# A decoder layer step on eight cores: ScalarE scales x, reads of Q between the gated units, sample scores and layer norm sums further back in the order

### What does this kernel compute?

```python
q, k, v, a, g = split(rmsnorm(x, norm_mix_g) @ w_in)        # 768, 768, 768, 256, 256
u   = a * sigmoid(g)                                         # gated unit
att = dilated_attention(q, k, v, rpb_table)                  # (128,1), (512,4), (2048,16)
c   = silu(layernorm(causal_dwconv(u, conv_w, conv_b)))      # 31 taps, 256 channels
x   = x + concat([att, c]) @ w_out
mk, mv = rmsnorm(mem, norm_mem_g) @ w_xk, rmsnorm(mem, norm_mem_g) @ w_xv
x   = x + cross_attend(rmsnorm(x, norm_x_g), mk, mv, w_xq, w_xo)
h   = rmsnorm(x, norm_ffn_g)
x   = x + (silu(h @ w_gate) * (h @ w_up)) @ w_down
y   = rmsnorm(x, norm_final_g)
```

### Which lines change?

The product of x and the gain moves from one GpSimd operation to eight of ScalarE, one for each tile of 128 channels. VectorE reads the four Q slices after the first gated unit and ahead of the second. TensorE does the sample scores of a chunk behind the transposes of the probabilities; GpSimd makes the low part of K1 ahead of the first bias. ScalarE reads the transposed probabilities ahead of the memory's root, and makes the last two softmaxes ahead of its read of memory slice 1. The two sums of the layer norm (L1, L2) each come one step later on TensorE, VectorE and ScalarE follow, and four more of the convolution's 124 operations go ahead of the last pair's scores.

```diff
--- before.py
+++ after.py
@@ -162,11 +162,15 @@
         names += [("VT", c - 1, i) for i in range(2)]
         if c >= 2:
             names.append(("PV", c - 2))
-        names += [("S", c - 1, h, i) for i in range(2) for h in range(2)] + [("SS", c - 1)]
+        names += [("S", c - 1, h, i) for i in range(2) for h in range(2)]
+        if c == PAIRS:
+            names.append(("SS", c - 1))
+        names += [("PT", c - 1, h, i) for h in range(2) for i in range(2)]
+        if c < PAIRS:
+            names.append(("SS", c - 1))
         if c == 3:
             names.append(("NM",))
-        names += [("PT", c - 1, h, i) for h in range(2) for i in range(2)]
-    names += [("SPT", i) for i in range(3)] + [("L1",), ("PV", PAIRS - 1), ("L2",), ("SPV",), ("SOT",)]
+    names += [("SPT", i) for i in range(3)] + [("PV", PAIRS - 1), ("L1",), ("SPV",), ("L2",), ("SOT",)]
     names += [("N", 0)]
     names += [("X", 0), ("X", 1), ("X", 2), ("X", 3), ("XS",)]
     names += [("XST",), ("XPT", 0), ("XPT", 1), ("XAS",), ("XA", 0), ("XA", 1), ("XAT",)]
@@ -415,7 +419,7 @@
                     sp.wait_ge(*pair_used(BEFORE[n]))
                 elif n in IN_X:
 
-                    sp.wait_ge(xg_made, 1)
+                    sp.wait_ge(xg_made, KC)
                     sp.wait_ge(h_lo, KC)
                     sp.wait_ge(squared, KC)
                 elif n >= LATE_PAIR:
@@ -570,14 +574,6 @@
             for t, name in ((g_tab, "g_scratch"), (e_tab, "e_scratch"), (o_tab, "o_scratch")):
                 pool.dma_start(A[name], t[:, :]).then_inc(tabs_stored, 16)
 
-            pool.wait_ge(vec_in, 16)
-            for k in range(KC):
-                pool.wait_ge(x_in[k], 16)
-
-            pool.wait_ge(h_lo, KC)
-            pool.tensor_tensor(xg[:, :, :], x_all[:, :, 0:OT], vec[:, V_MIX:V_MIX + KC].unsqueeze(2).broadcast_to([P, KC, OT]),
-                               ALU.mult).then_inc(xg_made, 1)
-
             pool.wait_ge(tabs_stored, 48)
 
             def load_strip(head):
@@ -644,8 +640,8 @@
 
             pool.wait_ge(squared, KC)
             load_keys(0)
+            low_part(pool, lo_by_pool, ("K", 1))
             build_bias(0, 0)
-            low_part(pool, lo_by_pool, ("K", 1))
             build_bias(0, 1)
             load_keys(1)
             for c in range(1, PAIRS):
@@ -779,7 +775,7 @@
             split_slice(("G", 0), h, [(0, GLU_COLS)])
             split_slice(("A", 1), h, [(0, GLU_COLS)])
             split_slice(("G", 1), h, [(0, GLU_COLS)])
-            pe.wait_ge(xg_made, 1)
+            pe.wait_ge(xg_made, KC)
             for j in range(4):
                 dense_slice(("Q", j), xg)
 
@@ -853,11 +849,11 @@
                 if c == 1:
                     for j in range(4, PAIRS):
                         dense_slice(("Q", j), xg)
+                turn_p(c - 1, 0)
+                turn_p(c - 1, 1)
                 sample_scores(c - 1)
                 if c == 3:
                     memory_sums()
-                turn_p(c - 1, 0)
-                turn_p(c - 1, 1)
 
             def memory(j):
                 split_slice(("M", j), m_part, [(0, NM)], (lambda kc: pe.wait_ge(m_lo, kc // 4 + 1)) if j == 0 else None)
@@ -911,10 +907,9 @@
                                         ident[0:SROWS, 0:SROWS])
                 last.then_inc(ready, 1)
             memory(4)
-            ln_sums("L1", yc, (conv_step, 2 + len(CONV)))
             values(c - 1)
             memory(5)
-            ln_sums("L2", ln_t, (ln_act, 1))
+            ln_sums("L1", yc, (conv_step, 2 + len(CONV)))
 
             pe.wait_ge(vs_in, 16)
             pe.wait_ge(sp_turned, 3)
@@ -926,6 +921,7 @@
                     last = pe.matmul(out[rows, 0:2 * P], pT_s[0:n, t, rows], vs[:, t, cols] if t < KT else vs_new[:, cols],
                                      start=t == 0, stop=t == KT)
             last.then_inc(ready, 1)
+            ln_sums("L2", ln_t, (ln_act, 1))
             memory(6)
             pe.wait_ge(s_scaled, 1)
             out, ready = take("SOT")
@@ -1084,8 +1080,15 @@
                     square(k - 2)
             for k in range(4, KC):
                 square(k)
+            def scale_own(k):
+                act.activation(xg[:, k, :], x_all[:, k, 0:OT], ACT.Copy, scale=vec[:, V_MIX + k:V_MIX + k + 1]).then_inc(xg_made, 1)
+
             next_high(("K", 0))
+            for k in range(5):
+                scale_own(k)
             next_high(("V", 0))
+            for k in range(5, KC):
+                scale_own(k)
             next_high(("A", 0))
             for i, (a, n) in enumerate(((0, HALF), (HALF, HALF))):
                 src, done = filled(act, "N1", i)
@@ -1161,10 +1164,10 @@
                 next_high(("V", c))
                 if c == 2:
                     memory_squares()
+                read_turned_p(c - 1, 0)
+                read_turned_p(c - 1, 1)
                 if c == 3:
                     memory_root()
-                read_turned_p(c - 1, 0)
-                read_turned_p(c - 1, 1)
                 if c == 4:
                     act.wait_ge(mn_made, KC)
 
@@ -1193,9 +1196,9 @@
             c = PAIRS
             read_turned_v(c - 1)
             read_values(c - 2)
-            read_memory(1)
             softmax(c - 1, 0)
             softmax(c - 1, 1)
+            read_memory(1)
             read_memory(2)
             act.wait_ge(s_stat, 2)
             act.activation(srow[:, :], srow[:, :], ACT.Exp, bias=sstat[:, 1:2], accum_out=sstat[:, 2:3]).then_inc(s_exp, 1)
@@ -1213,10 +1216,10 @@
                 read_up(act, "SPT", i)
                 act.sem_inc(sp_turned, 1)
             read_memory(4)
+            read_values(PAIRS - 1)
+            read_memory(5)
             act.wait_ge(ln_dve, 2)
             act.activation(ln_t[:, :, :], yc[:, :, :], ACT.Square).then_inc(ln_act, 1)
-            read_values(PAIRS - 1)
-            read_memory(5)
             src, done = filled(act, "L2")
             act.activation(rms[:, 0:OT], src[:, 0:OT], ACT.Sqrt, bias=eps[:, 0:1], scale=1.0 / CW).then_inc(done, 1)
 
@@ -1377,7 +1380,8 @@
             for i, at in enumerate((V_LG, V_LB)):
                 dve.tensor_scalar(half_vec[:, 2 * i:2 * i + 2], vec[:, at:at + 2], 0.5, None, ALU.mult).then_inc(conv_step, 1)
             inv = tok_inv[:, 0:GLU_COLS]
-            for c in range(2):
+
+            def gated_unit(c):
                 src, done = filled(dve, "A", c)
                 if c:
                     dve.wait_ge(u_made, 4)
@@ -1408,8 +1412,10 @@
                 read_up(dve, "Q", j)
                 dve.sem_inc(q_made, 1)
 
+            gated_unit(0)
             for j in range(4):
                 read_q(j)
+            gated_unit(1)
             dve.wait_ge(u_made, 8)
 
             def conv(units):
@@ -1429,7 +1435,7 @@
                            .then_inc(conv_step, 1)
 
             numbered = list(enumerate(CONV))
-            PARTS = [0, 23, 46, 69, 90, 101]
+            PARTS = [0, 23, 46, 69, 90, 105]
 
             def bias_scores(c, hh):
                 dve.wait_ge(bias_made, 2 * c + hh + 1)
@@ -1508,17 +1514,17 @@
             dve.sem_inc(done, 1)
             dve.wait_ge(s_exp, 1)
             dve.reciprocal(sstat[:, 3:4], sstat[:, 2:3]).then_inc(s_stat, 1)
+            src, done = filled(dve, "SPV")
+            dve.wait_ge(s_stat, 3)
+            dve.tensor_scalar(so_nat, src[0:SROWS, 0:2 * P], sstat[:, 3:4], None, ALU.mult).then_inc(s_scaled, 1)
+            dve.wait_ge(s_scaled, 1)
+            dve.sem_inc(done, 1)
             read_up(dve, "L2")
             dve.reciprocal(rms[:, 0:OT], rms[:, 0:OT]).then_inc(ln_dve, 1)
             dve.wait_ge(ln_dve, 3)
             for c in range(2):
                 dve.tensor_tensor(yc[:, c, :], yc[:, c, :], rms[:, 0:OT], ALU.mult).then_inc(ln_dve, 1)
             dve.sem_inc(ln_dve, 1)
-            src, done = filled(dve, "SPV")
-            dve.wait_ge(s_stat, 3)
-            dve.tensor_scalar(so_nat, src[0:SROWS, 0:2 * P], sstat[:, 3:4], None, ALU.mult).then_inc(s_scaled, 1)
-            dve.wait_ge(s_scaled, 1)
-            dve.sem_inc(done, 1)
 
             src, done = filled(dve, "SOT")
             for e in range(2):
```

### Where does the old version spend its time?

One profiled execution on the slowest core, in us unless ns is written; L12 is line 12 of the kernel. 1 busy time (PEld: TensorE's weight loads), 2 busy tenths in 40 slices (PEclk: granted clock), 3 DMA queues, 4 the chain that ended last, 5 costly groups with the idle time before them and its releaser, 6 DMA issues.

```text
span 422.4 us, 7805 instructions; the slowest of 8 cores (417.7 to 422.4 us)
## 1 busy us (share of the span) xinstructions
PE 400.1 (95%) x3095; PEld 375.7 (89%) x3095; DVE 198.0 (47%) x497; ACT 130.2 (31%) x251; POOL 148.0 (35%) x202
## 2 busy tenths in 40 slices
PE   8979679999999999988999999999999999999994
PEld 7969679889889898888798897799999999999993
DVE  3898836666969674665322226312333333320002
ACT  4944203225343443574532404324000000020000
POOL 7961905919191868544244300024000000001220
PEclk9999969999999999999999999999999999999998
DMA  7999885959999699999899898229889899998601
GB/s 217 327 326 256 260 180 145 246 147 288 212 266 178 139 161 233 306 340 315 304 330 325 250 347 300 101 79 292 262 286 285 278 286 282 286 289 284 211 0 53
DMA packets 22171, 102.10 MB, mean 242 GB/s; under 512 B 4732, under 2 KB 7512, under 8 KB 13836
## 3 DMA queue, kind: packets, MB, share of 16 engines
q1 hardware_dynamic: 18576, 85.71, 63.6%
q0 software_dynamic: 3392, 15.85, 17.5%
q10 hardware_dynamic: 168, 0.06, 0.1%
HBM read 91.90 MB, written 14.45 MB: 252 GB/s over the span
## 4 chain that ended last, share of the span: by engine, by line
PE 81%; DVE 10%; ACT 4%; DMA 2%; issue 2%; SPq 1%; DVEq 0%; ACTq 0%
PE bank L737 31%; PE bank L721 24%; PE bank L1037 10%; PE bank L880 5%; PE bank L802 2%; PE bank L821 2%; DVE yc L1428 2%; DMA raw<-w_dram 2%; DVE u_e L1396 2%; DVE tok_inv L1311 2%; PE bank L810 1%; PE bank L926 1%; PE bank L837 1%; PE bank L791 1%; PE bank L1006 1%
## 5 line engine op out<-in xcount | busy, mean ns | idle before, releaser
L737 PEld LDWEIGHTS bank<-xn,raw 128*128 128x128 f32 x832 | 96.5, 190 | 1.0 <-issue 1.0
L737 PE MATMUL bank<-xn,raw 128*128 128x136 f32 x832 | 96.8, 279 | 0.6 <-issue 0.6
L721 PE MATMUL bank<-h,w_hi 128*128 128x356 f32 (+1 forms) x384 | 81.0, 329 | 8.3 <-DVE q_blk L1405 6.4
L681 POOL TENSOR_SCALAR xn<-xT,vec 128x136 f32<-128x136 f32 x24 | 19.0, 793 | 183.6 <-DVEq L1541 183.6
L721 PEld LDWEIGHTS bank<-h,w_hi 128*128 128x128 f32 x384 | 65.5, 192 | 10.2 <-issue 7.8
L392 POOL TENSOR_TENSOR w_lo<-raw,w_hi 128x1024 fp32r<-128x1024 f32 x18 | 43.0, 2389 | 61.0 <-ACT w_hi L1053 60.9
L721 PE MATMUL bank<-h,w_lo 128*128 128x356 f32 (+1 forms) x192 | 49.3, 325 | 0.0
L1053 ACT ACTIVATE w_hi<-raw 128x1024 fp32r<-128x1024 f32 x30 | 31.5, 1054 | 54.0 <-PE bank L721 30.3
L737 PE MATMUL bank<-mixT,raw 128*128 128x136 f32 x352 | 41.6, 279 | 0.0
L737 PEld LDWEIGHTS bank<-mixT,raw 128*128 128x128 f32 x352 | 41.3, 190 | 0.1
L1037 PE MATMUL bank<-gated,raw 128*128 128x136 f32 x352 | 40.9, 279 | 0.0
(11 more groups left out here) (203 smaller groups left out, 549.2 us busy)
## 6 DMA issues: line engine op xcount, KB each, us to landing
raw<-w_dram SPq DMA_DIRECT2D x63, 1024.0 KB, 7.0
ks_T<-ks_dram POOLq DMA_DIRECT2D x5, 768.0 KB, 10.6
out_ks_dram<-ks_T SPq DMA_DIRECT2D x5, 768.0 KB, 9.4
vs<-vs_dram POOLq DMA_DIRECT2D x1, 3840.0 KB, 17.8
out_vcs_dram<-vs SPq DMA_DIRECT2D x5, 768.0 KB, 12.9
strip<-e_scratch_dram POOLq DMA_DIRECT2D x12, 256.0 KB, 8.1
x_all<-x_dram SPq DMA_DIRECT2D x8, 356.0 KB, 9.2
out_ck_dram<-ck_dram SPq DMA_DIRECT2D x3, 768.0 KB
```

The source lines that it names most:

```text
L681: pool.tensor_scalar(xn2[:, k, :], xT[:, k, :], vec[:, gain + k:gain + k + 1], None, ALU.mult)\
L721: last = pe.matmul(out[:, 0:cn], wt[i][:, w], rhs[:, kc, part, c0:c0 + cn], start=kc == 0 and m == 0, stop=kc == KC - 1 and m == 2)
L737: last = pe.matmul(out[:, 0:OT], w[:, kc * P:(kc + 1) * P], rhs[:, kc, 0:OT], start=kc == 0, stop=kc == KC - 1)
```

### How fast was the old version?

| | before |
|---|---|
| median of 3 runs | 425.28 us (424.79 to 425.33) |
| profiled execution, its time | 424.26 us |
| its span on the slowest core (3) | 422.4 us |
| spans of the 8 cores | 417.7 to 422.4 us |
| mean granted clock of the cores | 0.987 to 0.995 |
| TensorE busy | 400.1 us (95%) |
| VectorE, ScalarE, GpSimd busy | 198.0, 130.2, 148.0 us |
| HBM traffic | 252 GB/s over the span |

### What was expected?

TensorE was taken to bound the kernel from input to output projections, busy 400.1 of 422.4 us. Terms 1.9 + 4.4 + 2.4 + 2.7 + 1.1 - 0.5 gave 12.0 us, taken as 11.3: 414.0 us, range 410.5 to 418.5.

### What happened to the run time?

Run time went down by 1.1%.

The changed kernel took 418.94 us (median, 418.52 to 423.12) against 425.08 us for the kernel before, run beside it: a ratio of 0.9885, 95% interval 0.9856 to 0.9913. That is 6.1 us, about half of the 11.3 us that were forecast.

The account below looks back on a forecast made before the run.

Parts of the forecast that it names:

- a gap under 2 us may keep the full clock: At K1, after TensorE's wait: a shorter gap may avoid the granted clock of 0.77, minus 2.4 us on this core.
- The wait for the low part of slice A0: TensorE's first wait, for VectorE's low part beside GpSimd's scaling of x: minus 1.9 us, passed on through the norm sums.
- K1 sooner by 4.4 us: Second wait, for reads freeing the PSUM banks of Q0 and Q1: K1 starts near 50.9 instead of 55.3 us.
- K1 at full clock: K1 slice: 10.3 us at granted clock 0.77, later K slices 7.84; minus 2.4 us, less on cores with higher mean clock.
- The first sample scores and the memory's root: Later TensorE waits: about 0.8 us less at the first sample scores and 0.3 us less at the memory root.
- The last transposes and the sums of the layer norm: Waits of 1.4 us (L1 sums) and 1.3 us (last transposes) go, minus 2.7; L2's chain less hidden, plus 0.5 us.
- the forecast's other terms: Gains of 1.9, 4.4, 2.4 and 2.7 us less 0.5, without the 1.1 us at sample scores and memory root.
- with slack: The two shared weight loads start about 1.4 us later, with slack; no time was charged for it in the sum.

### Why the gain was half of what was forecast

**The main cause.** The change moved the sample scores behind the transposes of the probabilities, and this alone costs 3.0 to 5.3 us. With that one part undone the kernel took 435.21 us against 440.55 for the changed kernel beside it (0.977 of the kernel before against 0.989). With that part alone the kernel before became slower, 427.68 against 424.67 us (1.008, 1.0047 to 1.0113). The scores' unit now falls on the PSUM bank of the first transposed block, so TensorE waits until ScalarE has read that block: 0.4 us in an ordinary pass, and 2.2 to 5.8 us in the pass from K2 to K3, where ScalarE first squares the memory (1.91 us), on five cores after a wait for the memory's transfer. (A pass is the work from one key slice, K1 to K5, to the next.) In the profile it is one line, which stands on all eight cores (here core 0; L833 are the sample scores, pT the transposed probabilities; 3.8 us in four waits, the longest 2.6):

```profile
PE bank L833 <- ACT pT L1131: 3.8, 4, 2.6
```

With the square moved behind those reads the line fell to 1.5 us, the longest wait to 0.4, and the time to 436.64 us, by 3.9 us. Undoing the move also sets back TensorE's own order; no run changed the bank and left that order. The profile names the read as what ended each wait.

**The low clock behind the wait.** After the wait of 2.6 us on core 0 TensorE's granted clock was 0.66 from 95 to 100 us, a mix of its two levels; with the square moved it was 1.00 through the whole pass. The drop doesn't always follow a wait of a given length: core 1 waited 2.2 us in that place and kept 1.00, and with the reads of Q behind both gated units two cores had 0.82 in K1 behind 1.8 and 1.9 us. The forecast's guess that a gap under 2 us may keep the full clock is thus not borne out as a rule. The Trainium skill, "TensorE: Matmul & The Clock Gate" (What's actually happening), says that the clock is either 1.2 or 2.4 GHz and is lowered when the engine is idle; the trace agrees as far as it goes: core 5, idle for 5.8 us in that place, was granted 0.51 from 98 to 103 us.

**The sum, step by step**, with the median core's starts (before and after; Q0 is the first query slice, M0 the first memory slice, O0 the first slice of the output projection):

- The wait for the low part of slice A0, 1.9 us, was to go with GpSimd's product of x beside it. Right: on core 3, as on two others, VectorE's operation had taken 3.5 to 3.6 us and takes 1.2 to 1.4 now, and Q0 starts 2.3 us sooner (41.9 to 39.6). With the product back on GpSimd Q0 started 1.9 us later, and the kernel took 441.79 us in its one run against 440.55. The Trainium skill, "SBUF — State Buffer" (Who interferes with whom), says that a VectorE instruction with two SBUF inputs contends with a GpSimd instruction that reads SBUF for a lock that one of them holds; the trace agrees: 3.54 us beside GpSimd's 2.02 us, 1.23 us without it. The same section of the Trainium skill says that the order of issue decides who blocks; the trace does not agree here, as VectorE's instruction started first, at 22.88 against 23.31 us, and was the one that took longer.
- K1 sooner by 4.4 us, as VectorE reads the Q slices between the two gated units and no longer behind both. The size was right, the reason less than half of it. K1 starts 6.7 us sooner with all of the early part (forecast: 1.9 + 4.4 = 6.3), 4.4 of them beyond Q0's 2.3. But with the reads behind both gated units again K1 lost only 1.9 us, and the kernel took 0.9908 against 0.9885 of the time before, within the intervals. The rest goes with two other things. First, on four of the eight cores what ended the wait before K1 (2.3 to 4.1 us) had not been the reads of Q but K1's own low part, which GpSimd made behind the first bias. Core 1 before:

```profile
PE bank L721 <- POOL w_lo L392: 2.3, 1, 2.3
```

```profile
46.59 2.10 POOL L632 TENSOR_TENSOR bias<-strip,kmask 128x128 f32<-128x128 f32 x4 [14.79 <-DMA strip<-o_scratch_dram]
...
50.31 2.37 POOL L392 TENSOR_TENSOR w_lo<-raw,w_hi 128x1024 fp32r<-128x1024 f32 x1
```

The change makes this low part ahead of the bias; it now starts at 39.1 to 41.5 us (core 6: 46.9), and no core's K1 waits for it. The forecast, read from core 3 alone, had no term for this move. Second, on the cores that did wait for the reads, part of VectorE's time ahead of them was a stall beside GpSimd. Core 3 before:

```profile
44.61 2.39 POOL L392 TENSOR_TENSOR w_lo<-raw,w_hi 128x1024 fp32r<-128x1024 f32 x1
...
44.72 2.44 DVE L1396 SCALAR_TENSOR_TENSOR u_e<-sq 128x128 f32<-128x128 f32 x1 [0.52 <-ACT sq L1098]
```

There the eight writes of the gated units had taken 8.1 us and take 1.8 now (median core 3.5 and 1.9). In the trace of core 0 after the change GpSimd makes K1's low part first and then waits 4.3 us for the bias strips to land, and the writes fall into that wait. No run put the low part back behind the bias, so how the 2.5 us divide stays open.

- K1 at full clock, 2.4 us on one core and less on others. Right: the slice took 9.6 us on the median core and takes 8.0, a gain of 1.6 us, at a granted clock of 1.00 on seven cores (before: 0.77 to 0.84 on six).
- The first sample scores and the memory's root, 0.8 + 0.3 = 1.1 us gained by doing the scores behind the transposes and the root behind ScalarE's reads. **This is the step that failed.** It counted the waits that the new order removes, and they did go, but put at nothing the wait for the bank that the new order asks for. In place of 1.1 us won, 3.0 to 5.3 us were lost by this part. From K2 to M0 the median core lost 5.8 us (88.5 to 94.3): 3.8 in the pass with the square and 2.0 in the three behind it.
- The last transposes and the sums of the layer norm, 2.7 us less 0.5. Right by the traces: from M0 to O0 the kernel takes 37.6 us instead of 40.5, and both waits are gone. It is not the scores' doing: with them alone moved the stretch takes 40.5 us, with them alone undone 37.7. No run undid this part by itself.

So 8.2 us were won by K2 and 2.9 us among the memory slices, 11.1 together, where the forecast's other terms come to 10.9; 5.8 were lost between, which leaves 5.3, and the median core's span fell by 5.4 us. That the other terms fit so well is in part luck, as the 4.4 us had other causes than the forecast gave.

**The late weights, a side effect on single cores.** The forecast let two weight loads start about 1.4 us later, "with slack". They go into the space of x and wait for the product of x, which ScalarE ends at about 27 us where GpSimd ended it between 24 and 28. On most cores there was slack, on one there was not. On the profiled core 6 GpSimd's own loads (mask, strips, keys) were asked for at 26.70 us, ahead of the weights at 27.26, and ScalarE waited 11.3 us for K1, V1. With the square moved, one core had the same order (26.55 ahead of 28.08) and waited 10.0 us. On every other core of these traces that has ScalarE's product the weights were asked for first, and the wait was 6.1 us or less. That this order decides is inferred from these two cases, and no run set it. It fits the profiled 423.12 us (K1 starts at 52.4 us on core 6 and at 46.9 on the median core), but not the median: when the changed kernel ran again no core waited over 5.7 us and the ratio was the same.

### What carries over to other kernels?

Before an operation is moved to fill a wait, look up what it will need at its new place: in a rotation of PSUM banks the order of the units also decides whose read each unit stands behind, and a reader with other work in its program (here a square of 1.9 us behind a transfer) then stops TensorE. A duration in front of a critical read is worth splitting into work and stall before its removal is priced; moving the other engine may win the same time. A wait is also worth reading on more than one core: on four of eight another engine ended the wait before K1 than on the slowest core. And when gains are added up along one engine, ask which later event doesn't move with them: of 1.9 us won at K1, half was gone at K2 and all at K3, where waits for a low part and for the memory's transfer stood.

### What did the runs show of the hardware?

A VectorE operation on 128 x 8 elements took eleven times its own time beside GpSimd. Core 0 of the changed kernel, timeline:

```profile
177.27 2.37 POOL L396 TENSOR_TENSOR w_lo<-raw,w_hi 128x1024 fp32r<-128x1024 f32 x1 [5.01 <-ACT w_hi L1049]
177.28 2.38 DVE L1434 SCALAR_TENSOR_TENSOR yc<-u_s,vec,yc 128x8 f32<-128x8 f32 x1
...
182.82 0.21 DVE L1434 SCALAR_TENSOR_TENSOR yc<-u_s,vec,yc 128x8 f32<-128x8 f32 x1
```

The same instruction takes 2.38 us beside GpSimd's and 0.21 us alone. Unexpected too was how much went with the order in which two queues asked for their loads: with GpSimd's loads 0.6 and 1.5 us ahead of the weights ScalarE waited 11.3 and 10.0 us for a weight pair, with the weights first 6.1 us at most on 38 cores. These are two cases, and no run set the order.
